# Expert selection by blocks of 32 slots with deferred tile ends, and GLA states kept in SBUF, in a two-layer RWKV-7/GLA backbone with PEER experts

## The chip, the cores and the metric

One core of a Trainium2 chip runs the whole program in one launch. The metric is the device time of one execution in microseconds (us), lower is better. Repeated executions of this kernel differ by 0.2% (6125.85 to 6138.05 us in three runs). Engines are named as in the profile: PE is the matrix engine, DVE the vector engine, ACT the scalar engine, POOL the GpSimd engine, which here only issues the gathers, and SP issues most other DMAs.

## The reference, cut to what matters

Two layers work on 512 latent tokens and 256 context tokens of width 1024, all in float32. Layer 0 mixes tokens by RWKV-7, layer 1 by a chunked gated linear attention (GLA); behind each stands PEER, a retrieval of experts.

```
# GLA (layer 1): 4 heads, key width 128, value width 256, chunks of 64 tokens, both directions
z = h @ w_in                        # q, k, v (then a 3x3 depthwise convolution and silu), g, low-rank gates
o = o_intra + q_dec @ s             # s is the 128x256 state of a head before the chunk
s = decay[..., None] * s + k_dec.T @ v
y = (o * rsqrt(mean(o*o) + eps) * head_norm * silu(g)) @ w_o

# PEER (both layers), for blocks of 128 tokens
q = xb @ wq                                    # 8 heads, 2 halves of 128
s = q . sub_keys                               # 16 x 128 scores a token
sv, si = top_k(s, 16); top_s, top_pos = top_k(sums of pairs, 16)
gate = softmax(top_s)
out = sum over 8*16 = 128 experts of gate * gelu(u[idx] . xb) * v[idx]
```

The context tokens are needed through layer 0 only, so PEER runs on six tiles of 128 tokens in layer 0 and on four in layer 1.

## The kernel before, in words

The program is a row of stages. Each stage is a block in which every engine has its own instruction list, held together by semaphores, and which ends when all are done; then the next one starts.

**PEER** (`peer`, L2010 to L2351). A tile has 128 *slots*, one for each chosen expert of a token. For a slot POOL issues one indirect DMA (`gather`, L2090) that brings 128 rows of 8 KB, u and v of one expert for each token, into one of ten ring buffers. DVE multiplies the u half with `h` and sums it (the *dot*, L2333). After four dots (a *group*, 32 in a tile) ACT makes Gelu, four weights and four diagonal matrices `spread` (L2188, L2191, L2196), and PE adds weight times v over two banks in PSUM with one 128x512 matmul each (the *sum* of a slot, L2146). When the sum of slot j is done, its ring buffer is free and POOL may issue the gather of slot j + 10. So ten gathers at most are on their way or waiting for their sum.

The selection of the next tile's experts runs beside this, in four *blocks* of two heads: PE makes queries (L2125, 32 matmuls) and key scores (L2134) behind the sums of the slots in `QUERY_AT` and `SCORE_AT`, ACT moves them (L2165, L2170), DVE runs `select_vector`, two steps of which follow each dot from slot 24 on. All four blocks are selected before the tile in which they are used. At the tile's end DVE waits for the last sum, scales it (`acc`, L2344), adds it to `x` (L2347), normalises the softmax, closes the loop over the tiles, copies the indices (`ix`) and weights (`ga`), and only then starts the dots of the next tile (`vector_step`). The first tile's four blocks are selected ahead of any dot (`vector_first`). `h` has one buffer, loaded again by SP when the last dot is done. The last tile of a layer stands outside of the loop and has no selection beside it.

**GLA** has four stages: `gla_conv` (projection to q, k, v in 16 column groups on PE, convolution on DVE), `gla_chunks` (six tiles of two chunks; among others the sum k_dec.T @ v of each chunk, L1713, which ACT copies to `kvo`, L1750, and SP stores to DRAM), `gla_states` (loads these sums again, runs the recurrence over 11 steps in both directions on DVE, L1844, stores the states; meanwhile SP loads the two 4 MB weights `wg` and `wo`), and `gla_readout` (four latent tiles: the gate h @ wg, L1920, the product with the states, L1930, norm and gate on DVE, transposes, the projection by `wo`, L1350).

## Time and profile before

| what | value |
|---|---|
| runs | 6130.49 us median of 3 (6125.85 to 6138.05) |
| the profiled execution | 6132.65 us, its span 6130.8 us |
| PE, DVE, ACT, POOL busy | 77%, 53%, 23%, 24% of the span |
| gathers (queue q0) | 1342.26 MB of 1736.01 MB moved |
| mean granted PE clock | 0.896 of 2.4 GHz |

A row of the windows gives a stretch, its length, the busy time (and count) of PE, its weight loads, DVE, ACT and POOL, the granted clock (1 is 2.4 GHz, 0.5 is 1.2 GHz), and the share of the 16 DMA engines. A row of the timeline gives start, duration, engine, line, operation, output<-input, count of merged instructions, and in brackets the idle time of the engine before it and what ended that. A float32 matmul stands as two records.

### The profile page before, as it was taken

To read this page: it belongs to the slowest core of one execution; us is meant where nothing else is said; L and a number is where in the kernel's file an instruction comes from. 1 tells how busy PE (TensorE), PEld (TensorE's weight loads), DVE (VectorE), ACT (ScalarE), POOL (GpSimd) and SP (SyncE) were. 2 spreads that over 40 slices of the span, in tenths; PEclk is the share of its full clock that TensorE was granted. 3 is DMA by queue.
4 is the path that set the end of the run, shared out by engine and by line. 5 is a ranking of instruction groups with operands and counts; after the bars stand their busy time and mean duration, and the time that the engine had idled before them with its cause. 6 is when DMAs were issued, how large, how long until landed. Compare 5 with 4: busy or idle time off the path is not lost. (4 is left out here: it accounts for less than half of the span.)

```text
span 6130.8 us, 90460 instructions
## 1 busy us (share of the span) xinstructions
PE 4739.7 (77%) x32848; PEld 2672.8 (44%) x32848; DVE 3261.5 (53%) x6987; ACT 1379.5 (23%) x4079; POOL 1484.7 (24%) x1404
## 2 busy tenths in 40 slices
PE   8698888896737878787878877587484887878776
PEld 1244887885434334343434323255333433434332
DVE  0333555553546757575666744482324675757544
ACT  0102333331012222222222222114210222222222
POOL 0000000000003434343444444000000343434443
PEclk9799999998869989898999999798697899989899
DMA  8434222226567999999999999523535899999998
GB/s 333 148 113 141 73 67 65 80 65 179 182 230 320 416 379 419 375 413 383 415 420 378 419 399 420 208 77 113 230 149 206 334 417 384 409 383 410 404 420 350
DMA packets 551962, 1736.01 MB, mean 283 GB/s; under 512 B 70722, under 2 KB 338418, under 8 KB 382068
## 3 DMA queue, kind: packets, MB, share of 16 engines
q0 software_dynamic: 184320, 1342.26, 53.3%
q1 hardware_dynamic: 311412, 345.23, 17.0%
q10 hardware_dynamic: 55808, 43.10, 2.2%
q8 instruction: 240, 3.93, 0.3%
q14 instruction: 182, 1.49, 0.1%
HBM read 1607.63 MB, written 122.88 MB: 282 GB/s over the span
## 5 line engine op out<-in xcount | busy, mean ns | idle before, releaser
L2146 PE MATMUL pe_sum<-pe_ring,pe_spread 128*128 128x512 f32 x5120 | 2464.0, 638 | 737.6 <-ACT pe_spread L2196 737.5
L2333 DVE CUSTOM_DVE_ANT_0 pe_junk<-pe_ring,pe_h 128x1024 f32<-128x1024 f32 x1280 | 1569.7, 1226 | 1152.5 <-DMA pe_ring<-in_experts,pe_ix 1129.3
L2146 PEld LDWEIGHTS pe_sum<-pe_ring,pe_spread 128*128 128x128 f32 x5120 | 1016.1, 204 | 2138.1 <-issue 1183.0
L2090 POOL DMA_INDIRECT pe_ring<-in_experts,pe_ix x1180 | 1324.3, 1122 | 1893.4 <-PE pe_sum L2146 1654.8
L2188 ACT ACTIVATE pe_ge<-pe_dots 128x4 f32<-128x4 f32 x320 | 65.7, 205 | 2277.2 <-DVE pe_dots L2333 2277.2
L2090 POOL DMA_INDIRECT pe_ring<-in_experts,pe_chosen x100 | 104.9, 1049 | 1362.6 <-DVE pe_chosen L2294 1251.2
L2196 ACT ACTIVATE pe_spread<-ident,pe_w 128x128 f32<-128x128 f32 x1280 | 409.9, 391 | 29.1
L2125 PE MATMUL pe_pq<-pe_hT,pe_wq 128*128 128x128 f32 x2560 | 300.5, 279 | 42.9 <-DMA pe_hT<-scratch_h_feat 42.9
L2125 PEld LDWEIGHTS pe_pq<-pe_hT,pe_wq 128*128 128x128 f32 x2560 | 299.3, 196 | 59.4 <-DMA pe_hT<-scratch_h_feat 38.7
L2191 ACT ACTIVATE pe_w<-pe_ga,pe_ge 128x1 f32<-128x1 f32 x1280 | 273.2, 284 | 11.1 <-ACT pe_ge L2188 0.9
L898 POOL COPY rk_value<-rk_raw 128x256 f32<-128x256 f32 x24 | 9.7, 402 | 1043.9 <-POOLq L62 603.2
L635 PE MATMUL pj_ps<-pj_w,pj_xm 128*128 128x512 f32 x512 | 219.9, 592 | 0.0
L259 PE MATMUL mod_ps<-ada_w,cond_act 128*2 128x512 f32 x384 | 167.3, 599 | 16.7 <-DMA ada_b<-in_ada_b 16.7
L1037 PE MATMUL rk_ps<-rk_power 64*64 64x64 f32 x3072 | 171.9, 218 | 0.0
L973 ACT ACTIVATE rk_power<-rk_ps 128x512 f32<-128x512 f32 (+1 forms) x240 | 133.1, 555 | 142.0 <-PE rk_ps L1041 120.5
L935 DVE TENSOR_TENSOR rk_run<-rk_run,rk_ps 128x256 f32<-128x256 f32 x240 | 100.7, 420 | 116.3 <-PE rk_ps L1051 115.1
L1051 PE MATMUL rk_ps<-rk_run,rk_power 64*64 64x64 f32 x3840 | 149.4, 218 | 3.5
L635 PEld LDWEIGHTS pj_ps<-pj_w,pj_xm 128*128 128x128 f32 x512 | 97.3, 190 | 122.5 <-issue 122.5
L1037 PEld LDWEIGHTS rk_ps<-rk_power 64*64 64x64 f32 x3072 | 141.6, 135 | 0.0
L1041 PE MATMUL rk_ps<-rk_power 64*64 64x64 f32 x2304 | 141.6, 218 | 0.0
L1920 PE MATMUL gr_pg<-gr_wg,gr_hT 128*128 128x512 f32 x128 | 60.3, 632 | 98.7 <-DMA gr_hT<-scratch_h_feat 93.4
L1051 PEld LDWEIGHTS rk_ps<-rk_run,rk_power 64*64 64x64 f32 x3840 | 130.7, 135 | 6.3 <-issue 6.3
(301 smaller groups left out, 5086.2 us busy)
## 6 DMA issues: line engine op xcount, KB each, us to landing
ada_w<-in_ada_w SPq DMA_DIRECT2D x24, 2048.0 KB
rk_raw<-scratch_parts SPq DMA_DIRECT2D x48, 512.0 KB, 4.8
scratch_parts<-pj_o SPq DMA_DIRECT2D x42, 512.0 KB, 3.7
pe_ring<-in_experts,pe_ix POOLq DMA_INDIRECT x1180, 11.8
pe_wq<-in_peer_wq SPq DMA_DIRECT2D x16, 1024.0 KB, 13.6
scratch_mb<-rk_mbo SPq DMA_DIRECT2D x48, 256.0 KB, 3.1
scratch_kv<-gh_kvo SPq DMA_DIRECT2D x12, 1024.0 KB, 5.1
rs_map<-scratch_mb SPq DMA_DIRECT2D x22, 512.0 KB, 9.2
```

Of the source, the lines that this page charges most:

```text
L259: last = pe.matmul(ps[i][:, :], act[:, c, :], w[i][:, c, :], start=(c == 0), stop=(c == KD - 1))
L635: last = pe.matmul(ps[n % OB][:, cols], x[:, c, i * P:(i + 1) * P], full_w[m % 2][:, c, cols], start=(c == 0), stop=(c == KD - 1))
L973: sc.activation(powers[(j + 1) % 2][:, 4 * g:4 * g + 4, 0:w // C, :].rearrange("p u a n -> p u (a n)"), by_unit(POWER[g], w), ACT.Copy).th ...
L1037: last = pe.matmul(POWER[g][rows, o:o + C], turned_power[rows, :], powers[j % 2][rows, u, 0, :], start=True, stop=True)
L1041: last = pe.matmul(POWER[g][rows, o + C:o + 2 * C], powers[j % 2][rows, u, 0, :], turned_power[rows, :], start=True, stop=True)
L1051: last = pe.matmul(by_unit(RUN[g], C)[rows, u % 4, :], powers[j % 2][rows, u, 0, :], run[rows, u, :], start=True, stop=True)
L2090: pool.indirect_dma_start(ring[j % RING][:, :], None, table, bass.IndirectOffsetOnAxis(ap=index[:, j:j + 1], axis=0)).then_inc(gathered[j ...
L2125: last = pe.matmul(pq[b % 2][:, g, :], wq[:, c, (QB * b + g) * P:(QB * b + g + 1) * P], hT[:, c, :], start=(c == 0), stop=(c == KD - 1))
L2146: last = pe.matmul(sums[half][:, :], spread_w[o % DIAGS][:, :], ring[o % RING][:, D + half * 512:D + half * 512 + 512], start=(o == 0), st ...
L2191: sc.activation(w[:, o:o + 1], ga[:, o:o + 1], ACT.Copy, scale=ge[:, o:o + 1]).then_inc(weighed, 1)
L2196: sc.activation(spread_w[o % DIAGS][:, :], ident[:, :], ACT.Copy, scale=w[:, o:o + 1]).then_inc(spread, 1)
L2333: dve.tensor_tensor_reduce(junk[:, :], ring[j % RING][:, 0:D], h[:, :], 1.0, 0.0, ALU.mult, ALU.add, dots[:, j:j + 1]).then_inc(dotted, 1)
```

## The change

Two independent edits.

**PEER.** The selection is cut to blocks of 32 slots. While block b of a tile is worked on, block b + 2 is selected (`target`), of the next tile for b = 2 and 3. So two blocks instead of four are selected before the first dot, and the last tile of a layer now has selection beside its first two blocks. Queries go one quarter at a time behind the sums of the first four slots of every block, scores behind the fifth. ACT moves the queries after the first group of a block and before the second. The softmax is made for each block by itself: a subtraction, an exponential on ACT after the third group of a block, a normalisation before slot 14's selection steps. `ix` and `ga` are gone. At a tile's end DVE does the first six dots of the next tile (`AHEAD`) before it waits for the last sum. PE holds the first sum of a tile until `acc` has read the banks. `x` of the next tile is loaded at the end of a step instead of at its beginning.

**GLA.** The chunk sums are copied into `kvs` in SBUF and stay there; the recurrence (`scan`) runs in place, partly in `gla_chunks` and partly in `gla_readout`, whose tiles go from last to first. `gla_states` is gone. The matmuls of L1713 and L1930 alternate between the two 64-row halves (chunks c = 0 and 1) in the innermost loop. The gate projection moves to the end of `gla_conv`: 8 column groups of 8 matmuls, sigmoid on ACT, one product on DVE that also takes `head_norm` in, and a store; the readout loads it as `gT` and multiplies it in where ACT copied `yT` before.

```diff
+    gates = s("gates", (KD, P, LAT))
...
-    kv = s("kv", (CHUNKS, 2, P, GH, GV))
-    dec = s("dec", (P, CHUNKS, 2 * GH))
-    gst = s("gst", (CHUNKS, 2, P, GH, GV))
-    gla_conv(nc, t, h_feat, qkv)
+    gla_conv(nc, t, h_feat, qkv, gates)
...
+        kvs = held.enter_context(nc.sbuf_tensor("gla_kvs", [P, CHUNKS, 2, GH, GV], F32))
+        des = held.enter_context(nc.sbuf_tensor("gla_des", [P, CHUNKS, 2 * GH], F32))
+        gla_chunks(nc, t, k, h_feat, qkv, o0, qd, kvs, des)
+        gla_readout(nc, t, k, o0, qd, gates, kvs, des, mod, xs)
...
+def prior(d, c):
+
+    if d == 0:
+        return c - 1
+    return 0 if c == CHUNKS - 1 else c + 1
+
+
+def scan(dve, kvs, des, d, c):
+
+    for h in range(GH):
+        last = dve.scalar_tensor_tensor(kvs[:, c, d, h, :], kvs[:, prior(d, c), d, h, :],
+                                        des[:, c, d * GH + h:d * GH + h + 1], kvs[:, c, d, h, :], ALU.mult, ALU.add)
+    return last
...
+            def tensor_gates(pe):
+                for g, n in gate_at:
+                    pe.wait_ge(w_loaded[n], (PASSES + g + 1) * 16)
+                    if g == 0:
+                        pe.wait_ge(padded, 2 * (GROUPS - AT_ONCE + n) + 1)
+                    else:
+                        pe.wait_ge(gate_made, (g - 1) * AT_ONCE + n + 1)
+                    for c in range(KD):
+                        last = pe.matmul(psl[n][:, :], w[n][:, c, :], h[:, c, CTX:T], start=(c == 0), stop=(c == KD - 1))
+                    last.then_inc(gate_mm, 1)
...
+            def scalar_gates(sc):
+                for g, n in gate_at:
+                    at = g * AT_ONCE + n
+                    if g == 0:
+                        sc.wait_ge(finished, GROUPS - AT_ONCE + n + 1)
+                    else:
+                        sc.wait_ge(gate_made, at - AT_ONCE + 1)
+                    sc.wait_ge(gate_mm, at + 1)
+                    sc.activation(sig[n][:, 0:LAT], psl[n][:, :], ACT.Sigmoid).then_inc(gate_bent, 1)
+                    sc.wait_ge(gate_made, at + 1)
+                    sc.dma_start(gates[at], acc[n][:, 0:LAT]).then_inc(stored[n], 16)
+
+            def vector_gates(dve):
+                dve.wait_ge(hn_loaded, 16)
+                for g, n in gate_at:
+                    at = g * AT_ONCE + n
+                    dve.wait_ge(gate_bent, at + 1)
+                    dve.wait_ge(stored[n], 16 * (PASSES + g))
+                    dve.scalar_tensor_tensor(acc[n][:, 0:LAT], psl[n][:, :], hn[:, at % 2:at % 2 + 1], sig[n][:, 0:LAT],
+                                             ALU.mult, ALU.mult).then_inc(gate_made, 1)
...
                 pe.wait_ge(parts, S * n + 8)
                 for d in range(2):
-                    for c in range(2):
-                        tr = slice(c * C, c * C + C)
-                        if d == 1:
-                            pe.wait_ge(kv_moved, 8 * n + 2 * c + 2)
-                        for h in range(GH):
+                    if d == 1:
+                        pe.wait_ge(kv_moved, 8 * n + 4)
+                    for h in range(GH):
+                        for c in range(2):
+                            tr = slice(c * C, c * C + C)
                             o = flat(banks[1 + 2 * c + h // 2])[:, (h % 2) * GV:(h % 2 + 1) * GV]
                             last = pe.matmul(o, kd[tr, d, h * GK:(h + 1) * GK], vt[tr, h * GV:(h + 1) * GV],
                                              start=True, stop=True)
-                        last.then_inc(kv_mm, 1)
...
+                            if h == GH - 1:
+                                last.then_inc(kv_mm, 1)
...
+                        sc.activation(kvs[:, 2 * n + c, d, 2 * j:2 * j + 2, :].rearrange("p h n -> p (h n)"),
                                       flat(banks[1 + 2 * c + j]), ACT.Copy).then_inc(kv_moved, 1)
...
+            def scan_after(dve, did, n):
+
+                dve.wait_ge(kv_moved, 8 * n + 8)
+                for c in (2 * n, 2 * n + 1):
+                    if c:
+                        did.then(scan(dve, kvs, des, 0, c))
+                if n == CTX_TILES - 1:
+                    for c in range(CTX_CHUNKS - 2, -1, -1):
+                        did.then(scan(dve, kvs, des, 1, c))
...
+                pe.wait_ge(q_loaded, n * 16 + 16)
+                pe.wait_ge(scanned, SCANS * m + SCANS)
...
+                for h in range(GH):
+                    for d in range(2):
+                        for c in range(2):
+                            tr = slice(c * C, c * C + C)
+                            last = pe.matmul(ps[tr, h * GV:(h + 1) * GV], q[:, d * GH + h, tr],
+                                             kvs[:, prior(d, 2 * i + c), d, h, :], start=(d == 0), stop=(d == 1))
+                last.then_inc(read, 1)
+                yield
...
+                made = Tally(dve, scanned, SCANS * m)
+                for d, c in ((0, 2 * i), (1, 2 * i + 1)) if m == 0 else ((1, 2 * i + 2), (1, 2 * i + 1)):
+                    made.then(scan(dve, kvs, des, d, c))
...
+                dve.tensor_tensor(yh, yh, sm[:, 2, :].unsqueeze(2).broadcast_to([P, GH, GV]), ALU.mult).then_inc(gated, 1)
+                yield
+                dve.wait_ge(g_loaded, n * 16 + 16)
+                for half in range(2):
+                    dve.wait_ge(turned, n * KD + 4 * half + 4)
+                    if n and half == 0:
+                        dve.wait_ge(projected, n)
+                    dve.tensor_tensor(yT[:, 4 * half:4 * half + 4, :],
+                                      ps[:, half * 512:half * 512 + 512].rearrange("p (k n) -> p k n", n=P),
+                                      gT[:, 4 * half:4 * half + 4, :], ALU.mult).then_inc(turned_moved, 1)
...
+                rounds(scalar_part, sc, (0, -1))
+                rounds(vector_part, dve, (0, 0, 0, 0, -1))
+                rounds(tensor_part, pe, (0, 0, -1))
...
-    FIRST_SIDE = 24
     DIAGS = 8
-    QUERY_AT, SCORE_AT = (2, 22, 42, 62), (8, 28, 48, 68)
+    FIRST_SIDE, FIRST_SIDE_LAST, NORMALISE_AT = 10, 14, 14
+    AHEAD = 6
     ident = k["ident"]
     BLOCKS, HB = 4, PH // 4
+    BS = SLOTS // BLOCKS
...
+        def target(n, m, b):
+
+            if b + 2 < BLOCKS:
+                return n * BLOCKS + b + 2, b + 2
+            return (None, None) if m is None else (m * BLOCKS + b + 2 - BLOCKS, b + 2 - BLOCKS)
+
+        def following(n, m, b):
+            if b + 1 < BLOCKS:
+                return n * BLOCKS + b + 1, b + 1
+            return (None, None) if m is None else (m * BLOCKS, 0)
...
 
-                pool.wait_ge(ix_ready, n + 1)
                 for j in range(RING, SLOTS):
+                    if j % BS == 0:
+                        pool.wait_ge(selected, n * BLOCKS + j // BS + 1)
+                        pass_waits(pool, passed)
                     pool.wait_ge(summed, n * SLOTS + j - RING + 1)
                     pass_waits(pool, passed)
-                    gather(pool, j, ix)
+                    gather(pool, j)
...
+                    at, tb = target(n, m, o // BS)
                     pe.wait_ge(spread, n * SLOTS + o + 1)
+                    if o == 0:
+                        pe.wait_ge(finished, n * 3 + 2)
                     for half in range(2):
                         last = pe.matmul(sums[half][:, :], spread_w[o % DIAGS][:, :],
                                          ring[o % RING][:, D + half * 512:D + half * 512 + 512],
                                          start=(o == 0), stop=(o == SLOTS - 1))
                     last.then_inc(summed, 1)
-                    if m is not None and o in QUERY_AT:
-                        queries(pe, m, QUERY_AT.index(o))
-                    if m is not None and o in SCORE_AT:
-                        key_scores(pe, m, SCORE_AT.index(o))
+                    if at is not None:
+                        g = o % BS
+                        if g == 0:
+                            if o // BS == 2:
+                                pe.wait_ge(hT_in, m * 16 + 16)
+                            pe.wait_ge(q_moved, at - 1)
+                        if g < QB:
+                            query(pe, at, tb, g)
+                        if g == QB:
+                            pe.wait_ge(s_moved, at - 1)
+                            key_scores(pe, at, tb)
...
-                    if g % 5 in (1, 3) and g < 20:
-                        next(side, None)
-                for _ in side:
-                    pass
-                if m is not None:
-                    exponentials(sc, m)
+                    if at is not None and at_g == 0:
+                        sc.wait_ge(q_mm, at + 1)
+                        sc.wait_ge(s_mm, at - 1)
+                        move_queries(sc, at, tb)
+                    if at is not None and at_g == 1:
+                        sc.wait_ge(topped, at - 1)
+                        move_scores(sc, at, tb)
+                    if at_g == 2:
+                        after, ab = following(n, m, b)
+                        if after is not None:
+                            exponentials(sc, after, ab)
...
-                normalise(dve, 0)
+                dve.sem_inc(finished, 3)
+                for b in range(2):
+                    for _ in select_vector(dve, b, b):
+                        pass
+                normalise(dve, 0, 0)
+                for j in range(AHEAD):
+                    dot(dve, 0, j)
...
-                dve.wait_ge(selected, (n + 1) * BLOCKS)
-                dve.tensor_copy(ix[:, :], chosen[:, :]).then_inc(ix_ready, 1)
-                dve.wait_ge(chose, n * 3 + 3)
-                dve.tensor_copy(ga[:, :], prob[:, :, :].rearrange("p h n -> p (h n)")).then_inc(ga_ready, 1)
-                dve.wait_ge(ix_ready, n + 1)
-                dve.wait_ge(ga_ready, n + 1)
-                dve.wait_ge(h_in, n * 16 + 16)
-                side = iter(()) if m is None else select_vector(dve, m)
...
-                    if j >= FIRST_SIDE:
-                        next(side, None)
-                        next(side, None)
-                for _ in side:
-                    pass
+                for b in range(BLOCKS):
+                    at, tb = target(n, m, b)
+                    side = iter(()) if at is None else select_vector(dve, at, tb, n * SLOTS + b * BS + GROUP)
+                    after, ab = following(n, m, b)
+                    for j in range(b * BS, b * BS + BS):
+                        if j >= AHEAD:
+                            dot(dve, n, j)
+                        if j - b * BS == NORMALISE_AT and after is not None:
+                            normalise(dve, after, ab)
+                        if j - b * BS >= (FIRST_SIDE_LAST if b == BLOCKS - 1 else FIRST_SIDE):
+                            next(side, None)
+                            next(side, None)
+                    for _ in side:
+                        pass
+                if m is not None:
+                    for j in range(AHEAD):
+                        dot(dve, m, j)
...
-                if m is not None:
-                    normalise(dve, m)
```

PE, at the start of the loop over the tiles of `peer` in layer 0, before (L2146 is the sum of a slot, L2125 the queries, L2134 the scores; an ISA or REGISTER_ALU row waits or counts):

```order
L2055 ISA
L2146 MATMUL pe_sum<-pe_ring,pe_spread 128x512 x2
L2144 REGISTER_ALU
L2146 MATMUL pe_sum<-pe_ring,pe_spread 128x512 x2
...
L2122 ISA
L2125 MATMUL pe_pq<-pe_hT,pe_wq 128x128 x32
```

and now (L2165, L2140 and L2148 are the same three):

```order
L2163 ISA
L2165 MATMUL pe_sum<-pe_ring,pe_spread 128x512 x2
L2174 ISA
L2140 MATMUL pe_pq<-pe_hT,pe_wq 128x128 x8
L2161 REGISTER_ALU
...
L2165 MATMUL pe_sum<-pe_ring,pe_spread 128x512 x2
L2146 REGISTER_ALU
L2148 MATMUL pe_pc<-pe_keys,pe_qT 128x128 x4
```

The 32 query matmuls stood in one piece behind the third sum; now eight stand behind each of the first four sums of a block, and the scores directly behind the fifth.

ACT, in the same place, now (L2216 and L2221 are the weights and diagonals of a group, L2187 the move of the queries, L2213 the Gelu, L2191 the move of the scores):

```order
L2221 ACTIVATE pe_spread<-ident,pe_w 128x128 x4
L2223 REGISTER_ALU
L2224 REGISTER_ALU
L2187 ACTIVATE pe_qT<-pe_pq 128x512
L2212 REGISTER_ALU
L2213 ACTIVATE pe_ge<-pe_dots 128x4
L2214 REGISTER_ALU
L2216 ACTIVATE pe_w<-pe_prob,pe_ge 128x1 x4
```

Before, the move of the queries stood behind the second group of the tile; now it stands between the first and the second.

DVE, at the end of a tile in the loop, before (L2344 is `acc`, L2347 `x`, L2333 a dot):

```order
L2344 TENSOR_TENSOR pe_acc<-pe_sum,pe_ag 128x512 x2
L2345 REGISTER_ALU
L2347 TENSOR_TENSOR pe_x<-pe_x,pe_acc 128x1024
...
L2055 COMPARE_AND_BRANCH
...
L2320 COPY pe_ix<-pe_chosen 128x128
...
L2322 COPY pe_ga<-pe_prob 128x128
```

and now (L2348 is a dot, L2383 `acc`, L2386 `x`, the rows above them the last steps of a selection):

```order
L2304 TENSOR_TENSOR pe_cand<-pe_paf,pe_iota 128x512 x2
...
L2327 TENSOR_TENSOR pe_prob<-pe_ts 128x32
L2344 ISA
L2345 ISA
L2347 REGISTER_ALU
L2348 ISA pe_junk,pe_dots<-pe_ring,pe_h 128x1024
...
L2383 TENSOR_TENSOR pe_acc<-pe_sum,pe_ag 128x512 x2
...
L2386 TENSOR_TENSOR pe_x<-pe_x,pe_acc 128x1024
L2060 REGISTER_ALU
L2060 COMPARE_AND_BRANCH
```

Six dots (one row is shown) moved ahead of `acc` and of the branch that closes the loop.

## Rows read from the trace of the kernel before

**Rows 1.** Windows: PEER in steady flow, one tile, conv stage, states, readout

```profile
2070.00:2150.00 80.00, 63.63 (x127) 26.07 (x126) 56.18 (x137) 18.77 (x72) 33.77 (x32) 0.89 1.01 419
2197.00:2533.00 336.00, 281.62 (x800) 136.16 (x800) 218.94 (x522) 82.35 (x300) 141.92 (x128) 0.91 0.98 399
...
3946.00:4131.00 185.00, 166.92 (x512) 97.84 (x512) 145.47 (x232) 29.32 (x49) 0.00 (x0) 0.95 0.30 97
...
4380.00:4459.00 79.00, 0.00 (x0) 0.00 (x0) 37.58 (x89) 0.00 (x0) 0.00 (x0) 0.50 0.93 368
4459.00:4627.00 168.00, 146.87 (x416) 69.43 (x416) 44.75 (x40) 19.89 (x24) 0.00 (x0) 0.95 0.30 113
```

**Rows 2.** Timeline of DVE from slot 117 of tile 0 to slot 14 of tile 1

```profile
2149.80 1.23 DVE L2333 CUSTOM_DVE_ANT_0 pe_junk<-pe_ring,pe_h 128x1024 f32<-128x1024 f32 x1 [1.20 <-DMA pe_ring<-in_experts,pe_ix]
...
2174.74 1.22 DVE L2333 CUSTOM_DVE_ANT_0 pe_junk<-pe_ring,pe_h 128x1024 f32<-128x1024 f32 x1 [1.26 <-DMA pe_ring<-in_experts,pe_ix]
...
2186.52 1.29 DVE L2344 TENSOR_TENSOR pe_acc<-pe_sum,pe_ag 128x512 f32<-128x512 f32 x2 [10.56 <-PE pe_sum L2146]
...
2196.22 0.23 DVE L2320 COPY pe_ix<-pe_chosen 128x128 int32<-128x128 int32 x1 [6.39 <-issue]
...
2214.45 1.23 DVE L2333 CUSTOM_DVE_ANT_0 pe_junk<-pe_ring,pe_h 128x1024 f32<-128x1024 f32 x1 [4.42 <-DMA pe_ring<-in_experts,pe_ix]
...
2230.83 1.22 DVE L2333 CUSTOM_DVE_ANT_0 pe_junk<-pe_ring,pe_h 128x1024 f32<-128x1024 f32 x1 [2.10 <-DMA pe_ring<-in_experts,pe_ix]
```

**Rows 3.** Timeline of PE and POOL there, and landings of `h`

```profile
2204.13 8.00 PE L2146 MATMUL pe_sum<-pe_ring,pe_spread 128*128 128x512 f32 x12 [17.64 <-ACT pe_spread L2196]
...
2208.76 0.94 POOL L2090 DMA_INDIRECT pe_ring<-in_experts,pe_ix  x1 [20.53 <-PE pe_sum L2146]
...
DMA to landing us min/median/max: 5.4/8.2/9.4
```

**Rows 4.** Timeline of DVE: slot 127 of tile 4; slots 14 and 127 of tile 5

```profile
3543.18 1.23 DVE L2333 CUSTOM_DVE_ANT_0 pe_junk<-pe_ring,pe_h 128x1024 f32<-128x1024 f32 x1 [1.26 <-DMA pe_ring<-in_experts,pe_ix]
...
3589.10 1.23 DVE L2333 CUSTOM_DVE_ANT_0 pe_junk<-pe_ring,pe_h 128x1024 f32<-128x1024 f32 x1 [1.26 <-DMA pe_ring<-in_experts,pe_ix]
...
3872.72 1.23 DVE L2333 CUSTOM_DVE_ANT_0 pe_junk<-pe_ring,pe_h 128x1024 f32<-128x1024 f32 x1 [1.25 <-DMA pe_ring<-in_experts,pe_ix]
```

**Rows 5.** Timeline of DVE: second block chosen, then slots 0 and 14 of tile 0

```profile
1819.45 0.18 DVE L2294 CAST pe_chosen<-pe_idxf 128x32 int32<-128x32 f32 x1
...
1854.70 1.22 DVE L2333 CUSTOM_DVE_ANT_0 pe_junk<-pe_ring,pe_h 128x1024 f32<-128x1024 f32 x1 [0.36 <-DVE pe_ga L2322]
...
1887.79 1.23 DVE L2333 CUSTOM_DVE_ANT_0 pe_junk<-pe_ring,pe_h 128x1024 f32<-128x1024 f32 x1 [1.92 <-DMA pe_ring<-in_experts,pe_ix]
```

**Rows 6.** Timeline of ACT, PE, POOL: a group becomes sums, then a gather

```profile
2254.60 0.21 ACT L2188 ACTIVATE pe_ge<-pe_dots 128x4 f32<-128x4 f32 x1 [7.51 <-DVE pe_dots L2333]
...
2256.26 5.42 PE L2146 MATMUL pe_sum<-pe_ring,pe_spread 128*128 128x512 f32 x12 [1.16 <-ACT pe_spread L2196]
2261.51 7.31 PE L2125 MATMUL pe_pq<-pe_hT,pe_wq 128*128 128x128 f32 x64
...
2259.05 1.30 POOL L2090 DMA_INDIRECT pe_ring<-in_experts,pe_ix  x1 [1.20 <-PE pe_sum L2146]
```

**Rows 7.** Timeline of ACT: the table load ahead of the exponential at a tile's end

```profile
2178.49 1.28 ACT L2175 ACT_TABLE_LOAD   x1
```

**Rows 8.** Timeline of GLA: chunk stores (SP), recurrence (DVE), read and projection (PE)

```profile
4371.31 0.88 SPq L1613 DMA_DIRECT2D scratch_kv<-gh_kvo  x2
...
4386.34 9.84 DVE L1844 SCALAR_TENSOR_TENSOR gs_st<-gs_st,gs_de,gs_add 128x256 f32<-128x256 f32 x24 [3.61 <-DMA gs_add<-scratch_kv]
...
4480.16 6.31 PE L1930 MATMUL gr_ps<-gr_st,gr_q 128*64 128x256 f32 x32
...
4587.40 14.00 PE L1350 MATMUL gr_pg<-gr_wo,gr_yT 128*128 128x512 f32 x32 [0.74 <-ACT gr_yT L1949]
```

**Rows 9.** Timeline of PE in RWKV: 64x64 matmuls that alternate between halves

```profile
1010.83 2.37 PE L1007 MATMUL rk_ps<-rk_feat 64*64 64x128 f32 x60
```

516 lines of the change are left out of this document (221 added, 295 removed).

## The prediction

> **What bounds the kernel now.** I read the windows first, then the timeline of each engine at three places: the end of a tile, the start of a PEER stage, the second half of GLA. The ten PEER tiles take over half of the span. In their steady flow POOL issues 32 gathers in 80 us and the DMA engines are busy throughout, at 419 GB/s; over a whole tile of 336 us it is 399 GB/s [rows 1]. So PEER is bound by its gathers at 2.49 us a slot (24.94 us for the ten slots from 2149.80 to 2174.74 [rows 2]), and what a change can win there is time in which no gather is on its way. In the conv stage PE is busy for 167 of 185 us and the DMA engines for 30%; in the states stage PE does nothing for 79 us and DVE 38 us; the readout lasts 168 us, PE busy for 147 [rows 1].
>
> Where the gathers stop is seen at a tile's end [rows 2]. The last dot ends at 2175.97. DVE waits 10.56 us for the last sum, then 6.39 us of "issue" stand at the loop's branch, and the next dots start only at 2196.9. The ring is full by then: POOL sat idle for 20.53 us before the gather of slot 10 at 2208.76 [rows 3], whose row lands for the dot at 2214.45. From the last dot to slot 14 of the next tile (2230.83) it is 56.1 us for 15 slots, which the DMA would do in 37.4. At the start of a stage two blocks are chosen by 1819.6, but slot 0 is worked on at 1854.70 and slot 14 at 1887.79 [rows 5].
>
> **The change in PEER, part by part.** I need four small prices. Dots in a row stand 1.27 us apart (1.23 and the read of the sum). From a Gelu to the first matmul of its sums 1.66 us (2254.60 to 2256.26); from there to the gather that it frees 2.8 us (2259.05) [rows 6]. Issue to dot in an empty queue 5.7 us (2208.76 to 2214.45). Two sums are eight matmul records: a sum takes 1.72 us at 2.4 GHz (12 records in 5.4, less the overlap), and 3.4 at 1.2 GHz, which is what PE has after a long pause: 12 records took 8.0 us after 17.64 us of idle time [rows 3], and the gather came 4.6 us after the first matmul started, not 2.8. A quarter of the queries takes 1.83 us (64 records in 7.31 [rows 6]).
>
> *Start of a stage.* Two blocks are chosen by 1819.6 [rows 5]; the subtraction, the exponential (made meanwhile) and the normalisation add 1.4 us, so slot 0 at 1821.0, the fourth dot done at 1826.1, the first sum at 1827.8. Behind it stand now a quarter of the queries, a sum, and so on: 3.4 + 1.83 + 3 x 3.55 = 15.9 us until the queries are done, at 1843.7. ACT moves them (1.0 with the handing over) before the Gelu of the second group, so that group's sums start at 1846.4, the gather of slot 14 is issued at 1849.2 and its dot stands at 1854.9 instead of 1887.8. **33 us less, and 1.3 back** since the load of hT (0.5 MB at 419 GB/s) now falls into busy time: 32 in each layer, 64 in all.
>
> *The six tile ends with another loop step behind them.* From the end of the last dot: the rest of a selection (under 5 us) hides behind the load of `h`, which lands 8.2 us after issue [rows 3], so the six dots stand from 8.4 to 16.0, the last sum was there at 10.6, `acc` ends at 17.3. PE starts the new tile at 17.4, after 7 us of idle time, so I take its first sum at 1.2 GHz: slot 10's gather at 22.0, where before it was 32.8. Queries done at 33.3, second group's sums from 36.1, slot 14's gather at 38.9, its dot at 44.6; in the old count 45.8 from the last dot's start, against 56.1. The branch of 6.4 us [rows 2] stands between `acc` and slot 6 and is over by 25, before the queries are done: cost nothing, and 6 us if they were not there. 10.3 less 1.3 for hT is 9; other tile ends are a little shorter than this one, so I take 8, **48 in all**.
>
> *The last tile of a layer* had no queries: 45.9 us from 3543.18 to 3589.10 [rows 4]. Now it has, and comes to the same 45.8. Nothing.
>
> *Inside a tile.* From slot 14 to 127 it is 287.0 us in tile 0 [rows 5 and 2] and 283.6 in tile 5, which has no selection [rows 4], against 281.4 at 2.49. The 3.4 us between them are the old queries' price; **eight tiles give back some 20** (not 27, since DVE's steps may have a part in it). The new ones have their own price: at the head of 26 blocks (of 32, six stand at a tile's head and are counted above). From the end of the fourth dot: sums from 1.7, queries done at 16.0, moved by 16.9, second group's sums from 18.6, slot 14's gather at 21.4, dot at 27.1, while the DMA at 2.49 us would have it at 26.1. So 1.0 us each at 2.4 GHz. The granted clock over a tile is 0.91 [rows 1], so some of these stretches fall to 1.2 GHz in part; I take 2 us, between 0 (the queue absorbs it) and 4.5 (3.4 us of half clock in each): **52 us more**.
>
> *DVE in a block.* It now waits for the scores at slot 10, until about 22 us in my count, where its dot ended at 17.4, so slots 11 to 15 are up to 4 late. The gathers that hang on them have over 3 us to spare, since only the first two groups stand behind queries. Cost nothing. Removed copies and added normalisations are under 1 us each, in its idle time.
>
> *ACT* now changes tables four times a tile for the exponential and back, not once. The load takes 1.28 us and the exponential starts 0.02 us behind it [rows 7], so three more pairs cost 8 us of ACT a tile, behind the third group, where nothing waits for 5 us: nothing. The Trainium skill (ScalarE: Activation LUTs, What ACT_TABLE_LOAD costs) states 2.66 us for each change of set with its drain; by that a pair holds the fourth group back by 5.3 us and each block loses some 2 us more, 80 us in all. No such drain stands in this trace, so it only adds to the rival with late blocks.
>
> PEER together: -64 - 48 - 20 + 52 = **-80 us**.
>
> **The change in GLA.** *Conv:* 8 groups x 16 records of 0.43 us (32 of them in 14.00 [rows 8]) are 55 us on PE, the bound there, behind its last convolution matmul. The old tail behind that matmul, most of a group on DVE (145 us for 16 groups [rows 1], 9 each, and I take 8), hides; a new one of 2 us (sigmoid, product, store) comes. **+49** (45 to 58, if a part runs at 1.2 GHz). *Chunks:* the recurrence there is 12 steps of 1.7 us (24 instructions in 9.84 [rows 8]), on DVE behind the masks, where it idles until the next tile's keys: nothing, at most 20. The last stores are gone: the stage ended 6 us after 4371.3 for them. **-6.** *States:* **-79.** *Readout:* one tile in a chain: scan 3.4, read, four DVE instructions with the root 5.9, transposes 1.1, the projection of the tile before 13.9, two DVE instructions 2.5, handing over 0.5. The read took 6.31 us for 32 records [rows 8]; now neighbours use different halves, and in RWKV such matmuls take 2.37 us for 60 of 128 columns, 0.04 each [rows 9], where full ones take 0.11 [rows 6]. I take 3.6. The step is 30.9; three of them, a head of 22, a last projection less the overlapped instructions 11.4 and a tail of 5 make 131; PE pauses twice a step and starts slow again, which I price at 11: 142 instead of 168, **-26** (-40 to -10). The Trainium skill (TensorEngine Tiling, Overview) says that tiles of at most 64 rows or columns run side by side, up to twice as fast; without that the readout would be 11 us longer.
>
> GLA together: 49 - 6 - 79 - 26 = **-62 us**. Both: -142. The profiled execution took 6132.65 us, 2 above the median of 6130.49, so 6132.65 - 142 = 5990.7, and 2 less as a median of runs: **about 5989 us**.
>
> **Rivals.** (1) *The gathers never stop:* no stall at block heads, tile ends only the 37.4 us and two loads. For it: DMA is the bound, the margins that I find are under 1 us. It gives 52 + 7 from the blocks and 6 x 5 + 2 x 6 at ends, at most 100 more: 5890; halfway 5940. Against it: ACT's move between first and second group is a fixed chain. (2) *The block heads cost 4.5 us or more, or tile ends give nothing* because `h` lands late and holds six dots, and with them the sums: +65 or +48, 6037 to 6054. For it: the clock, and landings of `h` up to 9.4 us. (3) *GLA's readout is no shorter* (pauses of PE at half clock, a late 4 MB `wo`): 6020. (4) *Slower:* the stretch of four sums and 32 queries runs at 1.2 GHz throughout. It doubles from 14.3 to 28.5 us, ACT waits for it, and slot 14's dot comes 15 us late in 26 blocks: +370, 6330. It turns the whole change into a loss from 7.5 us a block on (26 x 5.5 = 142). Against it: the 64 query records in one piece ran at full speed, and PE is busy without a pause in that stretch.
>
> **How the numbers follow.** A difference of 0.2% (12 us) is what a measurement of this kernel can tell. Forecast (5955 to 6025) 0.5; rival 1 0.17; rival 2 0.2; rival 3 0.07; slower or no change 0.06. The range of 5915 to 6055 takes in half of rival 1 and all of 2 and 3. Faster by over 0.2% 0.94, within 0.02, slower 0.04.
>
> **What would show it.** A first dot 1.4 us after the second block is chosen; from the last dot to slot 14 46 us; 32 slots from a block's head in 80 to 84 us, with PE's four query pieces of 1.83 us and ACT idle between first and second group; granted clock near 0.9 in PEER; conv near 234 us; no states stage; a readout of 142 with the read at half its 6.31. The prediction is wrong if a block takes over 87 us, if dots wait for anything but DMA in mid-tile, or if the read keeps its time.

## The result and the profile after the change

The changed kernel takes 6070.28 us (median of 4 runs, 6064.19 to 6081.45), the kernel before 6133.06 beside it (4 runs): ratio 0.990, 95% interval 0.9887 to 0.9912, 63 us faster. 5989 was predicted, 5915 to 6055, so the forecast was too fast by 81 us and its range missed. The profiled execution took 6064.19 us, its span is 6062.0.

Where the time went, from the same marks in both traces (first and last instruction of a stage; DVE's dots in PEER, summed over the ten tiles):

| part | before | after | difference | predicted |
|---|---|---|---|---|
| PEER: first gather to slot 14, both layers | 168.7 | 104.7 | -64.0 | -64 |
| PEER: last dot to slot 14, six looped ends | 330.8 | 319.0 | -11.8 | -48 |
| PEER: the same, the two ends before a last tile | 91.5 | 102.3 | +10.8 | 0 |
| PEER: slot 14 to 127, eight tiles | 2295.5 | 2359.9 | +64.4 | +28 (-20 + 48) |
| PEER: slot 14 to 127, two last tiles | 567.0 | 572.7 | +5.7 | +4 |
| GLA: conv, first PE record to the chunks' first | 190.8 | 239.9 | +49.1 | +49 |
| GLA: chunks (and states) to the readout's first | 319.0 | 232.4 | -86.6 | -85 |
| GLA: readout to the norm behind it | 166.4 | 137.4 | -29.0 | -26 |
| everything else | | | -7.4 | 0 |

The sum is -68.8, as the spans (6130.8 and 6062.0) have it; the profiled execution of the change lay 6 us under its median. So PEER, for which -80 was forecast, gained nothing (3453.5 and 3458.6 us), and GLA gained 69.4 (from the last dot of the first PEER stage to the first gather of the second, 838.3 and 768.9 us). The windows of the changed kernel show the same; they answer to [rows 1] (columns: stretch, length, busy time and count of PE, PEld, DVE, ACT, POOL, granted clock, DMA share, GB/s), and are a tile, conv, chunks and readout:

```profile
2197.00:2533.00 336.00, 268.02 (x760) 130.66 (x759) 216.00 (x527) 86.69 (x297) 139.89 (x126) 0.93 0.98 398
3946.00:4187.00 241.00, 222.14 (x640) 122.26 (x640) 151.78 (x243) 34.08 (x57) 0.00 (x0) 0.96 0.33 104
4187.00:4420.00 233.00, 183.17 (x888) 137.46 (x888) 71.00 (x162) 103.58 (x206) 0.00 (x0) 0.79 0.22 65
4420.00:4556.00 136.00, 89.37 (x288) 45.93 (x288) 48.72 (x68) 2.45 (x5) 0.00 (x0) 0.79 0.30 110
```

In 336 us POOL issued 126 gathers where it issued 128 before, and PE's clock is no lower. The start of a stage is as forecast. DVE, where [rows 5] had 1819.45, 1854.70 and 1887.79, has the second block chosen, the first dot and slot 14 at:

```profile
1814.78 0.18 DVE L2323 CAST pe_chosen<-pe_idxf 128x32 int32<-128x32 f32 x1
...
1815.52 1.23 DVE L2348 CUSTOM_DVE_ANT_0 pe_junk<-pe_ring,pe_h 128x1024 f32<-128x1024 f32 x1
...
1852.63 1.22 DVE L2348 CUSTOM_DVE_ANT_0 pe_junk<-pe_ring,pe_h 128x1024 f32<-128x1024 f32 x1
```

**The end of tile 0** is where the first large term failed. DVE's timeline, which answers to [rows 2]: slot 127, the six dots ahead, `acc`, slot 6, slot 10, slot 14:

```profile
2146.53 1.23 DVE L2348 CUSTOM_DVE_ANT_0 pe_junk<-pe_ring,pe_h 128x1024 f32<-128x1024 f32 x1 [0.43 <-DMA pe_ring<-in_experts,pe_chosen]
...
2156.51 1.23 DVE L2348 CUSTOM_DVE_ANT_0 pe_junk<-pe_ring,pe_h 128x1024 f32<-128x1024 f32 x1 [3.95 <-DMA pe_h<-scratch_h_tok]
...
2157.79 1.23 DVE L2348 CUSTOM_DVE_ANT_0 pe_junk<-pe_ring,pe_h 128x1024 f32<-128x1024 f32 x1
...
2160.52 1.23 DVE L2348 CUSTOM_DVE_ANT_0 pe_junk<-pe_ring,pe_h 128x1024 f32<-128x1024 f32 x1 [1.49 <-DMA pe_ring<-in_experts,pe_chosen]
...
2163.69 1.23 DVE L2348 CUSTOM_DVE_ANT_0 pe_junk<-pe_ring,pe_h 128x1024 f32<-128x1024 f32 x1 [1.94 <-DMA pe_ring<-in_experts,pe_chosen]
...
2166.19 1.22 DVE L2348 CUSTOM_DVE_ANT_0 pe_junk<-pe_ring,pe_h 128x1024 f32<-128x1024 f32 x1 [1.26 <-DMA pe_ring<-in_experts,pe_chosen]
...
2168.69 1.22 DVE L2348 CUSTOM_DVE_ANT_0 pe_junk<-pe_ring,pe_h 128x1024 f32<-128x1024 f32 x1 [1.27 <-DMA pe_ring<-in_experts,pe_chosen]
...
2169.84 1.28 DVE L2383 TENSOR_TENSOR pe_acc<-pe_sum,pe_ag 128x512 f32<-128x512 f32 x2
...
2175.30 1.23 DVE L2348 CUSTOM_DVE_ANT_0 pe_junk<-pe_ring,pe_h 128x1024 f32<-128x1024 f32 x1 [2.82 <-issue]
...
2185.59 1.23 DVE L2348 CUSTOM_DVE_ANT_0 pe_junk<-pe_ring,pe_h 128x1024 f32<-128x1024 f32 x1 [5.26 <-DMA pe_ring<-in_experts,pe_chosen]
...
2201.02 1.22 DVE L2348 CUSTOM_DVE_ANT_0 pe_junk<-pe_ring,pe_h 128x1024 f32<-128x1024 f32 x1
```

and PE and POOL there (as [rows 3]): the last 4 sums, the first sum of the new tile; the gathers of slots 7 and 10:

```profile
2149.46 7.13 PE L2165 MATMUL pe_sum<-pe_ring,pe_spread 128*128 128x512 f32 x16 [1.29 <-ACT pe_spread L2221]
2171.18 3.78 PE L2165 MATMUL pe_sum<-pe_ring,pe_spread 128*128 128x512 f32 x4 [14.59 <-DVE pe_acc L2383]
...
2157.40 1.15 POOL L2108 DMA_INDIRECT pe_ring<-in_experts,pe_chosen  x1 [0.78 <-PE pe_sum L2165]
2175.81 1.52 POOL L2108 DMA_INDIRECT pe_ring<-in_experts,pe_chosen  x1 [17.27 <-PE pe_sum L2165]
```

The dots do not run in a row from 8.4 to 16.0 us. Only two do. `h` is there in time: the first dot starts 8.8 us behind the end of slot 127's (2147.8). But slots 2 to 5 each wait for their row, since the gathers are still coming at one in 2.5 us or more, and the sixth dot ends 22.1 us behind that mark. `acc` stands behind it, and PE's first sum behind `acc`: it starts at 23.4 us, where 17.4 was forecast (the mean of the eight ends is 23.5), and POOL is idle for 17.27 us. The last sum had been done for 13 us by then.

**The head of a block** is the second. PE from the first sum of block 1 of tile 1 on, ACT's move and next Gelu, and POOL's gather of slot 14 of that block:

```profile
2257.25 2.39 PE L2165 MATMUL pe_sum<-pe_ring,pe_spread 128*128 128x512 f32 x4 [2.85 <-ACT pe_spread L2221]
2259.43 3.23 PE L2140 MATMUL pe_pq<-pe_hT,pe_wq 128*128 128x128 f32 x16
2262.50 1.88 PE L2165 MATMUL pe_sum<-pe_ring,pe_spread 128*128 128x512 f32 x4
2264.22 1.95 PE L2140 MATMUL pe_pq<-pe_hT,pe_wq 128*128 128x128 f32 x16
...
2271.22 1.95 PE L2140 MATMUL pe_pq<-pe_hT,pe_wq 128*128 128x128 f32 x16
2275.34 3.41 PE L2165 MATMUL pe_sum<-pe_ring,pe_spread 128*128 128x512 f32 x4 [2.17 <-ACT pe_spread L2221]
...
2273.21 0.60 ACT L2187 ACTIVATE pe_qT<-pe_pq 128x512 f32<-128x512 f32 x1 [15.13 <-PE pe_pq L2140]
2273.70 0.20 ACT L2213 ACTIVATE pe_ge<-pe_dots 128x4 f32<-128x4 f32 x1
...
2279.56 0.94 POOL L2108 DMA_INDIRECT pe_ring<-in_experts,pe_chosen  x1 [5.74 <-PE pe_sum L2165]
```

The chain is the predicted one: the queries end, ACT moves them, and only then bends the second group, whose dots were ready from 2265.5. Counted from the end of the fourth dot (2255.55), the queries end at 17.6 (predicted 16.0), the second group's sums start at 19.8 (18.6), the gather is issued at 24.0 (21.4). The first piece of queries took 3.23 us, the others 1.95, and the sum behind the pause 3.41, others 1.88: these are the two levels of the clock, in part of the stretch. Over all 26 heads that do not stand at a tile's start the mean is 16.7, 18.9 and 22.2, and slot 14's dot stands at 28.5, not 27.1.

### The profile page after: what moved, and what is told of

Same layout as the page of the kernel before. It is cut to its first block and busy times, and to the rows that moved or that the text cites. A ratio compares the mean times of both kernels' runs of the same rounds, so it can differ in the third digit from the quotient of the medians.

```text
span 6062.0 us, 90684 instructions
## 1 busy us (share of the span) xinstructions
PE 4723.2 (78%) x32848; PEld 2675.2 (44%) x32848; DVE 3255.2 (54%) x7082; ACT 1451.6 (24%) x4161; POOL 1480.5 (24%) x1404
## 5 line engine op out<-in xcount | busy, mean ns | idle before, releaser
L2165 PE MATMUL pe_sum<-pe_ring,pe_spread 128*128 128x512 f32 x5120 | 2464.6, 635 | 751.1 <-ACT pe_spread L2221 634.7
L2108 POOL DMA_INDIRECT pe_ring<-in_experts,pe_chosen x1280 | 1425.1, 1113 | 3192.6 <-PE pe_sum L2165 1806.2
L2348 DVE CUSTOM_DVE_ANT_0 pe_junk<-pe_ring,pe_h 128x1024 f32<-128x1024 f32 x1280 | 1567.0, 1224 | 1068.2 <-DMA pe_ring<-in_experts,pe_chosen 1021.5
L2165 PEld LDWEIGHTS pe_sum<-pe_ring,pe_spread 128*128 128x128 f32 x5120 | 997.6, 201 | 2067.6 <-issue 1208.8
L2213 ACT ACTIVATE pe_ge<-pe_dots 128x4 f32<-128x4 f32 x320 | 65.4, 204 | 1814.0 <-DVE pe_dots L2348 1814.0
L2221 ACT ACTIVATE pe_spread<-ident,pe_w 128x128 f32<-128x128 f32 x1280 | 409.3, 390 | 30.9 <-ACT pe_w L2216 2.4
L2140 PEld LDWEIGHTS pe_pq<-pe_hT,pe_wq 128*128 128x128 f32 x2560 | 329.2, 202 | 118.9 <-issue 79.9
L2140 PE MATMUL pe_pq<-pe_hT,pe_wq 128*128 128x128 f32 x2560 | 327.1, 284 | 38.2 <-DMA pe_hT<-scratch_h_feat 38.2
L2216 ACT ACTIVATE pe_w<-pe_prob,pe_ge 128x1 f32<-128x1 f32 x1280 | 272.2, 283 | 11.1 <-ACT pe_ge L2213 1.0
L2187 ACT ACTIVATE pe_qT<-pe_pq 128x512 f32<-128x512 f32 x40 | 23.9, 597 | 622.3 <-PE pe_pq L2140 622.3
L2251 DVE MAX8 pe_sv<-pe_scores 128x8 f32<-128x128 f32 x160 | 38.4, 284 | 244.8 <-ACT pe_scores L2191 244.7
```

The source lines that it names most:

```text
L2108: pool.indirect_dma_start(ring[j % RING][:, :], None, table, bass.IndirectOffsetOnAxis(ap=chosen[:, j:j + 1], axis=0)).then_inc(gathered[j ...
L2140: last = pe.matmul(pq[b % 2][:, g, :], wq[:, c, (QB * b + g) * P:(QB * b + g + 1) * P], hT[:, c, :], start=(c == 0), stop=(c == KD - 1))
L2165: last = pe.matmul(sums[half][:, :], spread_w[o % DIAGS][:, :], ring[o % RING][:, D + half * 512:D + half * 512 + 512], start=(o == 0), st ...
L2216: sc.activation(w[:, o:o + 1], ga[:, o:o + 1], ACT.Copy, scale=ge[:, o:o + 1]).then_inc(weighed, 1)
L2221: sc.activation(spread_w[o % DIAGS][:, :], ident[:, :], ACT.Copy, scale=w[:, o:o + 1]).then_inc(spread, 1)
L2348: dve.tensor_tensor_reduce(junk[:, :], ring[j % RING][:, 0:D], h[:, :], 1.0, 0.0, ALU.mult, ALU.add, dots[:, j:j + 1]).then_inc(dotted, 1)
```

## Experiments

Ten kernels ran. Medians, ratios to the kernel before in the same series with 95% intervals, and the PEER marks of the table above (six looped ends; two last ends; eight tiles from slot 14 to 127), all in us:

| kernel | time | ratio | ends | last ends | eight tiles |
|---|---|---|---|---|---|
| the change (for comparison) | 6070.28 | 0.9900 (0.9887-0.9912) | 319.0 | 102.3 | 2359.9 |
| gla_only | 6075.36 | 0.9895 (0.9877-0.9913) | | | |
| peer_only | 6140.08 | 1.0008 (0.9997-1.0019) | | | |
| early_acc | 6037.02 | 0.9834 (0.9821-0.9847) | 283.7 | 98.0 | 2373.5 |
| order | 6041.66 | 0.9863 (0.9847-0.9878) | 291.9 | 95.2 | 2366.0 |
| before_order | 6135.24 | 1.0006 (0.9994-1.0019) | | | |
| late_move | 5994.35 | 0.9772 (0.9759-0.9786) | 301.7 | 99.8 | 2312.6 |
| thin_queries | 5948.00 | 0.9701 (0.9686-0.9716) | 287.0 | 94.6 | 2307.3 |
| no_exp | 6073.15 | 0.9897 (0.9878-0.9916) | | | |
| halves_apart | 6084.89 | 0.9918 (0.9898-0.9938) | | | |
| three | 5955.99 | 0.9719 (0.9706-0.9732) | 268.0 | 86.6 | 2317.2 |

Executions of one and the same PEER code differ in these marks: `peer_only` has 319.2, 104.6 and 2368.4, `halves_apart` 312.2, 105.3 and 2360.1, where the change has 319.0, 102.3 and 2359.9.

### Each half alone

`gla_only` is the changed kernel with the function `peer` of before, `peer_only` the kernel before with the new `peer`.

> The kernel before with only the GLA half of the change. Theory (the traces of before and after: from the last dot of the first PEER stage to the first gather of the second 838.3 us before, 768.9 after): the whole gain is GLA's, 69 us, so 6064 (6058 to 6070). Rival (the PEER half gave its share of the 63 us and GLA less than its stage shows): 6075 or more.

> The kernel before with only the PEER half. Theory: what the start of the two stages gives (2 x 32 us) is lost again at the heads of the blocks and at the tile ends, so the sum is 0: 6133 (6127 to 6141). Rival (the prediction's -80 is there and something else hid it): 6053.

The GLA half gives 1.05% (64 us, interval 53 to 75), the PEER half nothing. The median of `gla_only`, 6075.36, lies outside the 6058 to 6070 that I expected and just inside the rival's range, and the interval takes in the stage's 69 us as well as a smaller gain, so this run by itself does not decide. `peer_only` does: its interval (2 us less to 12 us more) has no room for 80. The product of the two ratios is 0.9903, the change's 0.9900, so the halves add up within the intervals, and the miss lies in PEER.

### The end of a tile

```diff
-    AHEAD = 6
+    AHEAD, ACC_AFTER = 6, 2
...
                 if m is not None:
-                    for j in range(AHEAD):
+                    for j in range(ACC_AFTER):
                         dot(dve, m, j)
...
                     dve.tensor_tensor(acc[:, cols], sums[half][:, :], ag[:, cols], ALU.mult).then_inc(finished, 1)
+                if m is not None:
+                    for j in range(ACC_AFTER, AHEAD):
+                        dot(dve, m, j)
```

> The changed kernel, with the two acc instructions of a tile's end put behind dot 1 of the next tile, not behind dot 5. Theory A (dots 2 to 5 wait for the rows of their slots, which land until 2168.5 in the trace after, so acc, and with it PE's first sum at 2171.2, comes 4.7 us late): PE's first sum 4 to 5 us earlier, slot 14 from the last dot in 48 us, not 53, at 8 tile ends: -38, 6032 (6026 to 6045). Theory B (the loop's branch or the load of h decides): no change, 6070.

Theory A holds. In `early_acc` PE's first sum of tile 1 starts at 2167.24 and waits for ACT's spreads, so for dot 3, and no longer for `acc`:

```profile
2167.24 3.66 PE L2165 MATMUL pe_sum<-pe_ring,pe_spread 128*128 128x512 f32 x4 [9.73 <-ACT pe_spread L2221]
```

That is 4.9 us earlier against slot 127 (dot at 2147.45), and as much on the mean of the eight ends. They give 39.6 us, of which the eight tiles take 13.6 back. That loss stands at the heads of block 3: slot 14's dot comes 29.4 us behind the end of the fourth dot there, against 27.4 in the change, and PE is through with the queries only at 17.6 to 19.0 us in five of the eight tiles, where in the change it is at 16.0 in six of eight; that is the lower clock in part of the stretch. Why it is lower there stays open. Part of it may be chance: two executions of the same PEER code, the change's and `peer_only`'s, stand 8.5 us apart in these tiles too (2359.9 and 2368.4).

The second edit leaves `acc` where it is and changes what the dots wait for. POOL issued the new tile's gathers as their buffers came free, slots 8 and 9 first, so two rows that nobody needs yet stood ahead of slot 0:

```diff
-                    for j in sorted(range(RING), key=lambda j: (j - SLOTS) % RING):
+                    for j in range(RING):
```

> The changed kernel, where POOL issues the next tile's first ten gathers in the order 0 to 9, not 8, 9, 0 to 7 (the order in which their buffers come free). Theory A (the six dots ahead of acc wait for rows, and two rows that nobody needs yet stand in front of them): slots 2 to 5 land up to 5 us earlier, dots 0 to 5 run in a row behind the load of h, acc ends 4 to 5 us earlier at 8 tile ends: -25 to -40, 6037 (6030 to 6048). Rival (POOL now waits for the sum of slot 120 before it issues anything, and the DMA queue runs dry there): no gain or a loss, 6065 to 6110.

> The kernel before with one edit: POOL issues the next tile's first ten gathers in the order 0 to 9. There the dots start 20 us behind the last one, at the end of the loop's branch, when all ten rows have landed, so by theory A the order gives nothing: 6132 (6126 to 6140). Rival (rows in the wrong order cost time wherever they are): 25 us or more less, under 6108.

In the changed kernel it gives 29 us (23 by the ratios): 34 at the ends (27.1 and 7.1), and the eight tiles take 6 back. Slot 5's row lands 16.4 us behind the end of the last dot on the mean of the eight ends, not 20.8, and `acc` ends at 19.0, not 23.4. The dots do not all run in a row: slots 4 and 5 still wait for their rows at nearly every end, and at tile 0's end slots 1 to 5 do. What the rival named happens too, but is small: POOL holds the gathers back, and the queue is not full there. In the same 10 us at the end of tile 0, the change and then `order`:

```profile
2140.00:2150.00 10.00, 8.71 (x18) 3.41 (x17) 8.49 (x24) 2.36 (x11) 4.21 (x4) 0.87 1.01 421
```

```profile
2140.00:2150.00 10.00, 10.00 (x18) 4.03 (x17) 8.56 (x22) 2.33 (x9) 3.62 (x3) 0.74 0.83 316
```

The other seven ends have 350 to 405 GB/s in such a stretch, where the change has 419 to 423, and the last of the ten rows lands 2.1 us later on the mean (28.0 and 25.8).

In the kernel before the same line gives nothing. Not all ten rows have landed when the dots start there, as the expectation has it: at the end of tile 0 the rows of slots 5, 6 and 7 land 22.5, 26.0 and 30.1 us behind the end of the last dot, and the dots start at 20.9. But each row is there before its own dot. DVE in the kernel before, the dots of slots 0 and 7:

```profile
2196.92 1.23 DVE L2333 CUSTOM_DVE_ANT_0 pe_junk<-pe_ring,pe_h 128x1024 f32<-128x1024 f32 x1 [0.34 <-DVE pe_ga L2322]
...
2206.24 1.23 DVE L2333 CUSTOM_DVE_ANT_0 pe_junk<-pe_ring,pe_h 128x1024 f32<-128x1024 f32 x1
```

So the order of the rows costs time only where the dots run ahead of them, which is what the change began to do.

### The head of a block

```diff
-                    if at is not None and at_g == 0:
+                    if at is not None and at_g == 1:
                         sc.wait_ge(q_mm, at + 1)
                         sc.wait_ge(s_mm, at - 1)
                         move_queries(sc, at, tb)
-                    if at is not None and at_g == 1:
                         sc.wait_ge(topped, at - 1)
                         move_scores(sc, at, tb)
```

> The changed kernel, where ACT moves the queries behind the second group's spreads and not behind the first's (the scores right after them, as before). Theory C (at a block's head the second group stands behind the move, PE goes idle and starts again at half clock, so slots 14 to 16 land 3 us late): this excess falls to under 1 us at 26 block heads, and 3 to 4 us go at 8 tile starts: -60 to -100, 5990 (5970 to 6012). Theory D (the four pieces of queries between the first four sums hold PE, wherever ACT moves them): -20 at most, over 6050.

76 us less, of which 47.3 in the eight tiles and 17.3 at the six looped ends, where a block also has its head (2.5 us at each of the eight ends, where 3 to 4 were expected). Theory C holds. PE and ACT of `late_move` at the same head: the first sum, the second group's Gelu, the first sum of the second group, the move:

```profile
2241.21 1.98 PE L2165 MATMUL pe_sum<-pe_ring,pe_spread 128*128 128x512 f32 x4 [2.84 <-ACT pe_spread L2221]
...
2255.33 1.88 PE L2165 MATMUL pe_sum<-pe_ring,pe_spread 128*128 128x512 f32 x4
...
2249.53 0.20 ACT L2213 ACTIVATE pe_ge<-pe_dots 128x4 f32<-128x4 f32 x1 [7.50 <-DVE pe_dots L2347]
...
2255.53 0.60 ACT L2187 ACTIVATE pe_qT<-pe_pq 128x512 f32<-128x512 f32 x1 [3.42 <-PE pe_pq L2140]
```

The spreads are ready 3 us before PE is through with the queries, so the second group's sum follows them without a pause, and at full clock. With the pause went the half clock behind it.

Is it the move, or the queries that it waits for?

```diff
-                for c in range(KD):
+                for c in range(1):
                     last = pe.matmul(pq[b % 2][:, g, :], wq[:, c, (QB * b + g) * P:(QB * b + g + 1) * P], hT[:, c, :],
-                                     start=(c == 0), stop=(c == KD - 1))
+                                     start=True, stop=True)
```

> The changed kernel where each query is one matmul in place of eight (1/8 of the columns of the features, so other experts are chosen), with ACT's move where the change has it. Theory C (the move waits for the queries, which last until 16 us behind the fourth dot): nothing is late any more at a block's head, so the gain is late_move's and the little that late_move leaves: 5985 (5965 to 6000). Theory D' (the move itself, not the queries' length, holds the second group): 6040 or more.

The price is in the queries' length: 122 us less, 37 more than expected and outside of the range (5965 to 6000). Theory D' is out. The eight tiles are as in `late_move` (2307.3 and 2312.6), so moving ACT's step took nearly all that the queries cost in mid-tile. What shorter queries win beyond that lies elsewhere: 20 us at the eight ends (381.6 against 401.5), where the queries stand between the first four sums and every sum frees a gather, 6 at the two starts, and 8 ahead of the first gather.

ACT's table changes were the other suspect. `no_exp` copies where the exponential was.

```diff
-                sc.activation(heads, heads, ACT.Exp).then_inc(expd, 1)
+                sc.activation(heads, heads, ACT.Copy).then_inc(expd, 1)
```

> The changed kernel with a copy in place of the exponential, so that ACT never changes tables in PEER (the probabilities are then not the reference's). My theory (the table changes lie behind the third group where ACT has time): 6070 within 10. Rival (each change of set delays the next group; by the Trainium skill's 2.66 us a change, ScalarE: Activation LUTs, What ACT_TABLE_LOAD costs, that is up to 2 us a block): 5990 to 6040.

6073.15 against 6070.28: nothing. By the Trainium skill's 2.66 us for a change of set (ScalarE: Activation LUTs, What ACT_TABLE_LOAD costs) it would have been up to 80 us, by the prediction's estimate. The trace does not agree: at the head shown above the two loads (1.28 us each, the exponential 0.01 us behind the first) stand between the third group's spreads and the fourth group's Gelu, and ACT then still waits 1.79 us for that group's dots:

```profile
2284.89 1.28 ACT L2196 ACT_TABLE_LOAD   x1
2286.18 0.23 ACT L2196 ACTIVATE pe_prob<-pe_prob 128x32 f32<-128x32 f32 x1
2286.43 1.28 ACT L2213 ACT_TABLE_LOAD   x1
2289.50 0.21 ACT L2213 ACTIVATE pe_ge<-pe_dots 128x4 f32<-128x4 f32 x1 [1.79 <-DVE pe_dots L2348]
```

### The readout's read

```diff
-                for h in range(GH):
-                    for d in range(2):
-                        for c in range(2):
+                for c in range(2):
+                    for h in range(GH):
+                        for d in range(2):
```

> The changed kernel, where the readout's read goes through all of one half of PE's columns and then all of the other, as before, and does not alternate. Theory E (alternating halves overlap, and the read takes 6.0 us only because PE runs at half clock there, granted 0.60): each of the four reads takes near 12 us, the readout 20 to 26 us longer, 6092. Rival (alternating does nothing; 6.0 is the 6.31 of before): reads of 6 us, 6070.

PE's timeline: the four reads with alternating halves (the change), then the third and fourth without (`halves_apart`):

```profile
4423.61 6.60 PE L1928 MATMUL gr_ps<-gla_kvs,gr_q 128*64 128x256 f32 x32 [7.54 <-DMA gr_q<-scratch_qd]
...
4442.12 5.88 PE L1928 MATMUL gr_ps<-gla_kvs,gr_q 128*64 128x256 f32 x32 [4.16 <-DVE gla_kvs L1382]
...
4476.01 6.00 PE L1928 MATMUL gr_ps<-gla_kvs,gr_q 128*64 128x256 f32 x32 [5.92 <-issue]
...
4510.08 6.04 PE L1928 MATMUL gr_ps<-gla_kvs,gr_q 128*64 128x256 f32 x32 [5.92 <-issue]
```

```profile
4466.70 8.73 PE L1928 MATMUL gr_ps<-gla_kvs,gr_q 128*64 128x256 f32 x32 [5.92 <-issue]
...
4503.94 8.86 PE L1928 MATMUL gr_ps<-gla_kvs,gr_q 128*64 128x256 f32 x32 [5.91 <-issue]
```

The windows over the third and fourth read have a granted clock of 0.60 and 0.60 in the first kernel, 0.72 and 0.70 in the second:

```profile
4476.00:4482.00 6.00, 5.99 (x32) 3.65 (x32) 0.00 (x0) 0.00 (x0) 0.00 (x0) 0.60 0.93 326
...
4510.00:4516.20 6.20, 6.04 (x32) 3.63 (x32) 0.00 (x0) 0.00 (x0) 0.00 (x0) 0.60 0.23 87
```

```profile
4466.70:4475.40 8.70, 8.70 (x32) 5.03 (x32) 0.00 (x0) 0.00 (x0) 0.00 (x0) 0.72 0.71 241
4503.90:4512.80 8.90, 8.86 (x32) 5.04 (x32) 0.00 (x0) 0.00 (x0) 0.00 (x0) 0.70 0.17 61
```

Alternating saves 2.8 us of 8.8, a factor of 1.46 although the clock is lower. Theory E has the right sign and too large a size: I expected 12 us, because I took the clock to stay at half for all of the longer read, and it came back up within it. The whole costs 15 us by the medians, not 20 to 26 (11 by the ratios, and 10.6 between the two PEER stages of the traces). The two kernels' intervals overlap a little; the reads' lengths are what tells. Length times granted clock is 3.6 us with alternating halves and 6.2 to 6.3 without, an estimate of either at full clock; before, at a granted clock of 1.00 and without alternating, a read took 6.31.

### All three PEER edits

> The changed kernel with all three edits: acc behind dot 1, ACT's move of the queries behind the second group, gathers of a new tile in the order 0 to 9. If the costs are separate (late_move -76, early_acc -33, order -25 to -40 but the last two mend the same wait, so together -45 to -65): 5940 (5925 to 5955). If the tile end has a further bound (half clock of PE in the first group, load of h): 5960 to 5975.

`three` is the change with these three diffs. 5956 us: 2.8% faster than the kernel before and 1.9% faster than the change. The three gains by themselves are 138 us; together they give 114, since two of them mend the same wait, and the time lies 1 us above the range that I expected and 4 below the rival's. At the end of tile 0 the two `acc` instructions end 13.2 us behind the last dot's end (2136.1), for which the prediction had 17.3, and the first sum starts at 17.3 (predicted 17.4):

```profile
2148.01 1.29 DVE L2382 TENSOR_TENSOR pe_acc<-pe_sum,pe_ag 128x512 f32<-128x512 f32 x2 [0.64 <-PE pe_sum L2165]
...
2153.39 3.78 PE L2165 MATMUL pe_sum<-pe_ring,pe_spread 128*128 128x512 f32 x4 [5.49 <-ACT pe_spread L2221]
...
2158.03 0.94 POOL L2108 DMA_INDIRECT pe_ring<-in_experts,pe_chosen  x1 [5.52 <-PE pe_sum L2165]
```

POOL's longest pause there is 5.5 us, not 17.3, and from the last dot to slot 14 it is 44.7 us on the mean of the six (268.0 / 6). The half clock of the first sum (3.78 us) remains.

## Why the prediction was wrong

**The six tile ends, -48 predicted, -11.8 measured.** The step that failed is "the six dots stand from 8.4 to 16.0". I priced them at 1.27 us each behind the load of `h`, as dots whose rows had landed. "The ring is full by then" was read too strongly from POOL's idle time: all ten gathers had been issued by then, but at tile 0's end the rows of slots 5 to 7 had not landed, and each came just ahead of its dot, since the dots started as late as 20.9 us behind the end of the last one. Once they start 8.8 us behind it, they are bound by the gathers at 2.49 us, which the same prediction names as PEER's bound: the first sum came at 23.5 us on the mean, not at 17.4, and 6 us at six ends is the whole miss of 36. `early_acc` takes `acc` out from behind the waiting dots, `order` shortens their wait, and they give 35 and 27 us at the six ends. "Cost nothing" for the branch was right: slot 6 is reached at 2175.3, before slot 10's row is even asked for.

**The two ends before a last tile, 0 predicted, +10.8 measured.** The same step: "comes to the same 45.8" used the same dots in a row, and 50.8 and 51.5 came.

**The block heads, +52 predicted.** The mechanism was right and the term too small. The slots from 14 on took 70 us more in the ten tiles, where 32 stood in the sum (52 for the heads, 20 given back by the old queries). The miss of 38 has two parts, which the landings of the rows tell apart (the gap between two landings less 2.49 us, mean of the six looped tiles that follow another tile). In blocks 1 to 3 slot 14 lands 1.8 us late, slot 15 another 0.3 and slot 16 another 0.8, together 2.9 where I had 2: I had stopped counting at slot 14, but the key scores stand ahead of the sum that frees slot 15's buffer. That is 22 us in 24 heads. And I let the tile's own head end at slot 14 as well; there slots 15 to 18 lose another 1.6 us, 13 us in eight tiles, with nothing of the kind before. The rest, 3 us, is in the last tiles, in rounding, and in two things that nearly cancel: slots 13, 17 and 18 lose another 0.3 us a head, and the old queries' price was given back whole, 27 us and not 20 (away from the heads a changed tile's rows are 2.2 us over 2.49 a slot, and tile 5's, which had no queries, were 2.3 before). `late_move` shows that most of it was avoidable. The 26 heads are right, though "of 32, six stand at a tile's head" is a miscount: 36 blocks have queries, and ten of them stand at a tile's start. Rival 2 (4.5 us a head, or ends that give nothing) named both places, but for the ends it had another reason, a late `h`, and `h` was on time. It priced them as one or the other, at 6037 to 6054; they came together, the ends with nearly all of theirs (47 of 48) and the heads with 38 of 65, and the range ended at 6055 because it took in only one of them.

**DVE in a block** was to be up to 4 us late at slot 11. At the head shown it idles 7.7 us for the scores and the dot is 6.9 late; the means of blocks 1 and 2 are 4.9 and 5.3. By the prediction's last paragraph dots that wait for anything but DMA in mid-tile were a sign of being wrong, and these waited for ACT's scores, as the count itself had foreseen. It cost nothing that I can find: PE was behind by itself, and from 2279.74 runs 29 records of sums without a pause. The other sign, a block of over 87 us, did not come: 32 slots from one slot 14 to the next took 80.7 to 86.2 us, 83.1 on the mean.

**Right:** the start of a stage (-64.0 for -64); ACT's table changes (nothing, by `no_exp`); conv (+49.1 for +49); chunks and states (-86.6 for -85); and the first sum of a new tile at half clock (3.78 us, where later ones take 1.88).

**The readout: right sum (-29 for -26), wrong terms.** The read takes 6.0 us, not the 3.6 that I took from full-clock rows of RWKV [rows 9], since PE has been idle for 5.92 us before the third and the fourth read and has a granted clock of 0.60 in them; by my own test ("if the read keeps its time") this step missed. A step with its projection lasts 33.9 and 34.1 us (4442.12 to 4476.01 to 4510.08), not 30.9. That the sum held is luck in part: there are only two such steps between four reads (the first pair has no projection: 18.5 us from 4423.61 to 4442.12), and the 11 us for pauses were partly in the reads. `halves_apart` shows that alternating the halves does help, by a factor of 1.46 here. The Trainium skill (TensorEngine Tiling, Overview) states up to twice as fast, and the trace agrees.

## What to carry to other kernels

When work is moved ahead across a boundary, price it by what will bind it in its new place: a dot costs 1.27 us when its row is there and 2.49 when it must wait for one, and what is queued behind it on its engine inherits the wait. Look in each queue for things that nobody needs yet standing ahead of what is needed now. An engine that both feeds a critical chain and serves a side task (ACT here) should take up the side task only where its input is there or nearly so (here one group of slots later), since a wait in the middle of the chain is paid by every engine behind it, and again in clock by PE.

## What the runs showed of the hardware

- PE's clock does not follow from the last pause alone. After 2.85 us of idle time the first sum and queries of the change's head took 2.39 and 3.23 us, after 2.84 us the same in `late_move` 1.98 and 1.95. What sets the level stays open.
- Table loads in an engine's slack made no difference that was measured: 6073 us with 5 of them in PEER, 6070 with 81.
- A gather around a tile's end (2140 to 2200) lands 11.2 us after issue in the median of 15, up to 16.4, against 5.4 for those issued into an empty queue. With two rows fewer ahead of it, slot 5's row landed 4.4 us earlier (`order`).
